# A zero product of bf16 behind each side product, in five stages of a two-block transformer kernel

## What was changed

A bf16 tile of zeros, 128 x 256, is cleared at the start by VectorE. Behind side products TensorE issues one more product, of the zero tile's first 128 columns by its first n columns. It is added to the accumulator of the main product that comes next but one, in another bank where there is one, so values don't change. n is 32 in qkv and pool, 64 in merge, 128 in wout, 256 in the experts and 64 in q. In `unit`, `step` puts it ahead of the first slice (after the waits at the head of the unit), `again` ahead of k = 4, after `mid`. In merge `again` is given in every unit and `step` in three of four, also for slots that are empty. In q it stands behind the values and the transposes, not behind the scores.

```diff
+ZERO_AT = 53040
+STEP_IN = {"qkv": 32, "merge": 64, "wout": 128, "experts": 256, "q": 64}
...
+        zero16, _ = at("zero16", [P, 256], ZERO_AT, BF16)
...
                     first, last = kt == 0, kt == 8 * nhalf - 1
+                    if step and k == 0 or again and k == 4:
+                        step_in(o[1 - (k == 0)], again if k else step, first)
...
+            def step_in(o, n, first=False):
+
+                pe.matmul(o[:, 0:n], zero16[:, 0:P], zero16[:, 0:n], start=first, stop=False, skip_group_check=True)
...
                     unit(u, u % SLOTS, half, 2, p, *x1, free=p - 1 if p > 1 else None,
-                         need=need_g(0) if u < 4 else None, parts=u == 1, mid=midway.get(u))
+                         need=need_g(0) if u < 4 else None, parts=u == 1, mid=midway.get(u),
+                         step=STEP_IN["qkv"] if u - 1 in after else 0, again=STEP_IN["qkv"] if u in midway else 0)
...
-                    unit(u, u % SLOTS, j % 2, 2, b, *x1, free=b - 1, mid=lambda: slot_work(g, i, s + 1), packed=True)
+                    unit(u, u % SLOTS, j % 2, 2, b, *x1, free=b - 1, mid=lambda: slot_work(g, i, s + 1), packed=True,
+                         step=STEP_IN["merge"] if s >= 2 else 0, again=STEP_IN["merge"])
...
                 unit(k, k % SLOTS, half, 2, B0["wout"] + pair, lambda kt: yh[:, kt, :], lambda kt: yl[:, kt, :],
-                     free=B0["wout"] + max(pair - 1, 0), need=need_y if pair == 0 else None, mid=mid)
+                     free=B0["wout"] + max(pair - 1, 0), need=need_y if pair == 0 else None, mid=mid,
+                     again=STEP_IN["wout"] if u in (0, 1, 3) or u >= 4 and u % 2 == 0 else 0)
...
+                        if u < 4 or u in (5, 7) or q == 15 or j and q < 3:
+                            step_in(o, STEP_IN["experts"])
...
                 unit(k, k % SLOTS, u % 2, 2, b, *(x5 if u < 32 else x6), free=b - 1,
-                     need=need_g(32) if u < 2 else need_g(40) if 32 <= u < 34 else None, mid=mid)
+                     need=need_g(32) if u < 2 else need_g(40) if 32 <= u < 34 else None, mid=mid,
+                     step=STEP_IN["q"] if u >= 36 and u % 2 == 0 else 0, again=STEP_IN["q"] if u >= 34 and u % 2 else 0)
...
             dve.memset(kcz[:, :, :, :], 0.0)
+            dve.memset(zero16[:, :], 0.0)
```

More of the change, by code:

```diff
@@ L598, in _, with unit @@
         def _(pe):
-            def unit(u, slot, half, nhalf, pair, rh, rl, mid=None, free=None, need=None, tile_of=None, packed=False, parts=False, ks=range(8)):
+            def unit(u, slot, half, nhalf, pair, rh, rl, mid=None, free=None, need=None, tile_of=None, packed=False, parts=False, ks=range(8), step=0, again=0):
                 pe.wait_ge(lo_half if parts else lo_ready, u + 1)
```

## The program it belongs to

```python
proj = rms(x, g) @ w_in                       # q, k, v of three branches, gates, pool, merge logits
o = nsa_attention(q, kc, vc, ks, vs, kw, vw, gates)
y = merge[:, :, 0] * attn_branch + merge[:, :, 1] * pool_branch
x = x + y @ w_out
...
for e in range(16):                           # two experts are chosen per token
    hid = silu(ht @ w_gate[e]) * (ht @ w_up[e])
    y = y + combine[:, e:e + 1] * (hid @ w_down[e])
...
q = apply_rope((u @ w_q).reshape(B, L, 8, 2, 128), cos, sin)   # second block
```

## The kernel as it stood

| | us |
|---|---|
| median of 3 runs | 3255.89 |
| lowest, highest | 3255.73, 3257.2 |
| span of the profiled execution | 3252.8 |
| time of the runs outside that span (median less span) | 3.1 |
| TensorE (PE) busy | 3191.9 |
| VectorE (DVE) busy | 1885.6 |
| ScalarE (ACT) busy | 1509.2 |
| GpSimd (POOL) busy | 183.8 |

### Its profile

How to read it: one execution, slowest core, us unless ns; L and a number is a source line. 1 busy time by engine, 2 the same in 40 slices (tenths; PEclk the granted TensorE clock), 3 DMA queues, 4 the chain that set the end, 5 groups by cost and what they waited for, 6 DMA issues and landing times.

```text
span 3252.8 us, 59500 instructions
## 1 busy us (share of the span) xinstructions
PE 3191.9 (98%) x25757; PEld 3094.3 (95%) x25757; DVE 1885.6 (58%) x1694; ACT 1509.2 (46%) x1596; POOL 183.8 (6%) x164
## 2 busy tenths in 40 slices
PE   8999999999999999999999999999999999999998
PEld 7998889999789999999999999999988999999998
DVE  7755554766777555544444445555776555545454
ACT  5455543655556654443433334433454434434343
POOL 2140000000021200000000000100001000000001
PEclk9999999999999999999999999999999999999999
DMA  8564443889764455555655555555434666666664
GB/s 257 158 186 132 143 137 123 278 287 292 272 224 155 140 162 176 174 177 180 180 174 177 181 177 175 184 170 177 149 128 144 194 194 193 195 192 193 192 194 147
DMA packets 552496, 598.39 MB, mean 184 GB/s; under 512 B 9920, under 2 KB 531136, under 8 KB 552320
## 3 DMA queue, kind: packets, MB, share of 16 engines
q1 hardware_dynamic: 550416, 589.18, 57.7%
q0 software_dynamic: 1760, 6.59, 0.7%
q10 hardware_dynamic: 144, 0.01, 0.0%
HBM read 593.64 MB, written 2.10 MB: 183 GB/s over the span
## 4 chain that ended last, share of the span: by engine, by line
PE 85%; DVE 7%; ACT 3%; DMA 2%; issue 1%; SPq 1%; POOL 0%; DVEq 0%; ACTq 0%; POOLq 0%
PE acc L620 23%; PE acc L625 23%; PE acc L623 23%; DVE low L1904 2%; ACT high L1320 2%; PE psx L1164 1%; PE acc L1066 1%; PE acc L1068 1%; PE acc L1067 1%; DMA raw<-in_w_expert_up 1%; PE acc L1149 1%; PE psx L1149 1%; PE psx L1147 1%; PE acc L1147 1%; PE acc L1148 1%
## 5 line engine op out<-in xcount | busy, mean ns | idle before, releaser
L620 PE MATMUL acc<-gh,high 128*128 128x256 f32 (+1 forms) x4416 | 900.6, 285 | 15.3 <-DVE low L1939 8.7
L623 PE MATMUL acc<-gl,high 128*128 128x256 f32 (+1 forms) x4416 | 887.0, 283 | 0.0
L625 PE MATMUL acc<-gh,low 128*128 128x256 f32 (+1 forms) x4416 | 886.6, 282 | 0.0
L2189 DVE TENSOR_TENSOR low<-raw,high 128x2048 fp32r<-128x2048 f32 x264 | 605.2, 2293 | 401.1 <-ACT high L1556 401.1
L1904 DVE TENSOR_TENSOR low<-raw,high 128x2048 fp32r<-128x2048 f32 x261 | 606.9, 2329 | 334.3 <-ACT high L1320 333.9
L1556 ACT ACTIVATE high<-raw 128x2048 fp32r<-128x2048 f32 x264 | 505.4, 1914 | 494.4 <-DMA raw<-in_mlp_w 486.6
L620 PEld LDWEIGHTS acc<-gh,high 128*128 128x128 f32 x4416 | 681.5, 189 | 26.6 <-issue 16.4
L625 PEld LDWEIGHTS acc<-gh,low 128*128 128x128 f32 x4416 | 679.4, 189 | 0.0
L623 PEld LDWEIGHTS acc<-gl,high 128*128 128x128 f32 x4416 | 677.7, 189 | 0.0
L1320 ACT ACTIVATE high<-raw 128x2048 fp32r<-128x2048 f32 x261 | 498.4, 1913 | 316.6 <-DMA raw<-in_w_kv 66.5
L625 PE MATMUL acc<-fh,low 128*128 128x272 f32 (+1 forms) x2048 | 408.8, 281 | 0.0
(11 more groups left out here) (465 smaller groups left out, 3558.5 us busy)
## 6 DMA issues: line engine op xcount, KB each, us to landing
raw<-in_mlp_w SPq DMA_DIRECT2D x256, 1024.0 KB, 5.4
raw<-in_w_in SPq DMA_DIRECT2D x59, 1024.0 KB, 5.2
raw<-in_a_w_in SPq DMA_DIRECT2D x40, 1024.0 KB, 5.1
raw<-in_w_expert_up SPq DMA_DIRECT2D x32, 1024.0 KB, 6.0
raw<-in_w_expert_down SPq DMA_DIRECT2D x32, 1024.0 KB, 5.2
raw<-in_w_kv SPq DMA_DIRECT2D x32, 1024.0 KB, 5.5
raw<-in_w_expert_gate SPq DMA_DIRECT2D x28, 1024.0 KB, 5.8
raw<-in_a_w_out SPq DMA_DIRECT2D x20, 1024.0 KB, 5.0
```

The lines of the kernel that those rows point to most:

```text
L620: pe.matmul(o[n], hw[:, k, c[n]], h, start=first and not (packed and n), stop=False, skip_group_check=packed)
L623: pe.matmul(o[n], hw[:, k, c[n]], l, start=False, stop=False, skip_group_check=packed)
L625: m = pe.matmul(o[n], lw[:, k, c[n]], h, start=False, stop=last, skip_group_check=packed)
L2189: dve.tensor_tensor(tile(low, k, k % SLOTS), tile(raw, k, k % SLOTS), tile(high, k, k % SLOTS).bitcast(F32), ALU.subtract)\
```

## A guess before measuring

TensorE's queue, busy 98% of the span, was taken to bound the kernel, with slack in the experts. Cost of 9.7 us less 5.9 us of regained pace gave 3.8 us more, 3259.7 us, range 3249.5 to 3268.5.

## Measured

The kernel needs nearly the same time, 0.20% more.

The changed kernel takes 3262.7 us (median of 13 runs, 3261.0 to 3264.8), the kernel before, run beside it, 3256.8 us. The ratio is 1.0020, 95% interval 1.0013 to 1.0027: slower by 5.9 us. The forecast was +3.8 us, 3259.7 us, "within 0.2%" the likeliest; the measured value lies on that border. One reading beforehand was off: the profiled execution was outside the span by 1.8 us (3261.1 against 3259.3), and the others by 1.7 to 2.1. Of the 3.1 us that I took as fixed time around the span, 1.3 were therefore spread between executions: with 1.8 us around its span of 3252.8, the profiled execution of the kernel before took 3254.6 us, as little as the fastest of the 13 runs beside the changed kernel. So the two profiles lie 6.5 us apart, and the medians 5.9.

The account below looks back on a forecast made before the run.

Parts of the forecast that it names:

- the 3.1 us that I took as fixed time around the span: Difference between the profiled span, 3252.8 us, and the median, 3255.89 us; the change was said not to touch it.
- the exception that it named: In the experts TensorE waits for the weights' split, so that stage has slack; half of the steps' 2.0 us vanishes.
- The uncovered load: Behind side products, a zero product delays the next f32 weight load until it starts: about 0.11 us, whatever its width.
- The term of the 25 empty slots: In merge, 25 zero products without a side product in front each uncover the same weight load, 0.112 us.
- The Trainium skill's rule: Would price a zero product at 25 to 109 ns by its width; the forecast rejected it as missing the uncovered load.
- Rival (a): Zero products cost about 0.03 us each and lock the fast pace everywhere: -6.7 us, 3249.2 us; chance 0.15.
- What it gives: Slow products turned fast in the five stages give back 4.2 us outside the experts and 1.7 there, 5.9 us.
- only at 256 columns do the rows promise the fast pace: Behind merge's 256-column masks nine of nine stretches were fast, so all of the experts' were taken as fast: 3.5 us, half counted.
- a share of 0.8: Fast share assumed behind narrow zero products in the four stages outside the experts, against 0.58 now; 4.2 us back.
- (b): The pace is only redrawn and the slow share stays, leaving cost alone: +9.7 to +11.0 us, 3265.6 to 3266.9; chance 0.23.
- the sign that I had set for it: A count of slow products that stays above some 2000 decides for a pace that is only redrawn.
- (c): The slow pace carries on into mlp1's 6144 products: 27.6 us more, 3287 us; chance 0.07.

Follow-up runs that it names:

- heavy: The changed kernel with each of the experts' 19 zero products of 256 columns issued four times; 3265.4 us, ratio 1.0022.
- twice: The changed kernel with every zero product of merge issued twice in a row; 3257.8 us, ratio 1.0007.
- ladder_main: The changed kernel with zero products of 32 to 256 columns added at 40 places in mlp1, behind main products; 3267.5 us in one run.

## Review

### Why the prediction was right or wrong

**What bounds the kernel: right where it matters most,** with the exception that it named. Merge and q answered to TensorE's queue; the experts showed 1.9 to 2.7 us of 6.1 in the medians (heavy). In qkv and wout the waits hid more than I allowed. The steps cost the same there, place by place, but without its slow products neither stage is longer than before. TensorE's waits fell by 1.0 us in qkv and pool (from 8.4, the first one aside, to 7.4), and behind wout the wait at L993 from 1.2 to 0.4 us (L1005 in the changed kernel). I had 1.2 and 0.7 us of cost in the two. That qkv came out near its forecast is luck.

**The cost: right in its mechanism, place by place.** The uncovered load is in the trace at 244.86 and 244.87, and a second product costs 0.02 us (twice). Width matters little for the price: 0.108 to 0.110 us behind f32 products at all four widths, 0.147 to 0.154 in the stream from 32 to 256 columns (ladder_main). The term of the 25 empty slots was mis-sized: 0.112 us forecast, 0.144 to 0.149 measured in three ways, 0.9 us more. I had taken a bf16 product behind f32 as its row and had none behind fp32r.

**The Trainium skill's rule** ("TensorE: Matmul & The Clock Gate", "Wait — 56ns, not 53.3ns?") of some 25 ns as the least distance between starts does describe the second product of twice: 0.02 us by the stage, 0.03 by the rows. It doesn't price the first. Rival (a) rested on the queue pulling a load past a product that has not begun; no run shows that.

**What it gives: wrong.** The slow products fell from 2717 to 2427 in all, worth 1.3 us, where I had 5.9: outside the experts 743 fewer, 3.3 us for 4.2, and in the experts 2.0 us lost where 1.7 were to come back. The step that failed is "only at 256 columns do the rows promise the fast pace". I had nine masks of 256 columns with a fast stretch behind each, but those masks come in pairs behind narrow products, always in one arrival. In the experts 256 columns left 1234 products slow where there had been 781. And merge, where I allowed the 64 columns a share of 0.8, kept 66 slow of 1536: 586 x 4.5 ns = 2.6 us back instead of 1.6. With 0.9 us more of cost for the empty slots, the stage came out at +3.7 us exactly, by two errors that cancel.

**The experts: wrong,** -0.7 us forecast, +3.1 in one profile and +5.0 in the other of the same program. The pace is worth little or nothing there (577 fewer slow products, the same time within the spread), steps cost at least 1 us of their 2.0 if the one profile without them (362.1) is typical, and 2.0 us are neither: they are there without any step. Its size varies by 2 us between executions, and what makes it larger behind a longer merge stays open.

**Rivals.** (a) is out. (b), the pace only redrawn, is what happened in qkv, wout and the experts, and not in merge and q. By the sign that I had set for it, a slow count above some 2000, (b) came: 2427. Its time, 3265.6 us or more, did not, as 1234 of these stand in the experts, where the pace is worth little, and as qkv and wout hid their steps. (c) did not come: mlp1 kept 6140 fast products.

**The sum.** Outside the experts 4.4 us were forecast and 3.7 measured (table), with 1.0 us too little cost in merge, too much in qkv and wout, and 0.9 us more given back in the forecast than in the count: errors that cancel, which is luck. What the 5.9 us have over the forecast's 3.8 comes, by the profiles, from the experts.

### What to carry to other kernels

A dummy product ahead of an f32 load is not free because it is small: it costs what it uncovers, here 0.11 us behind an f32 product and 0.15 us in the middle of a stream. Before a trick is spread over a kernel, its price belongs beside the length of what follows: at 4.5 ns a product it pays from 25 to 33 products on, and only where that stretch would else be slow. The same trick at 25 instead of 112 places was faster than before, though most of that gain lies in a stage that it leaves alone. And a result from nine places that all share one neighbourhood is one result; a ladder of places with what comes ahead varied by a few ns shows it in a single run.

### What the hardware showed

Two paces of one and the same product, 113.3 and 117.8 ns at full clock, hold over hundreds of products, and two columns more in the f32 product ahead, 3.4 ns, can turn one into the other. A bf16 product of 64 columns gave the fast one at 18 of 18 such places, 32, 128 and 256 columns at 10 of 18, 11 of 19 and 10 of 19, and in qkv, behind waits, 64 failed at 6 of 15.
